# Prompt differential heads merged into the attention stage of a hybrid decoder step

## The diff under test

The differential heads become a generator that yields step by step, and one attention stage runs it beside the sample stream; the selective heads follow it in the same second stream. The heads now have one PSUM slot pair, one pair of probability slots and one output bank (2), and the head's normalisation is done once per block of four heads. The sample starts with ten wide units (`EARLY = 10`), then makes the indexer's two passes, then goes on. The sample's top-k starts behind the indexer and takes two rounds instead of one behind each output step. Several buffers move to free space: the sample's probabilities into the rows of the sample's mix and the prompt's top-k work space, its scores into the prompt's score buffer, its second key buffer and `bias_a` into `KTB`.

```diff
-def prompt_differential_stage(nc, io, M, K):
+def prompt_differential(nc, io, M, K, S):
+    steps = []
+    for n, (i, h) in enumerate(heads):
+        begun = h == 0 and i > 0
+        steps += [("L", n)] + [("R", i - 1)] * begun + [("E", n)] + [("M", i - 1)] * begun + [("T", n), ("V", n)]
+        if h == B_H - 1:
+            steps.append(("N", i))
+    steps += [("R", NB - 1), ("M", NB - 1)]
+    prob = M.X[:, 0:2, :]
+    pt = M.X[:, 2, :].rearrange("p (k q) -> p k q", q=P)
...
+    def pe(eng):
+        for what, n in steps:
+            if what == "L":
+                if n:
+                    eng.wait_ge(o_sq, n)
+                if turned_blocks(n):
+                    eng.wait_ge(m_read, turned_blocks(n))
...
+            elif what == "T":
+                eng.wait_ge(comb_done, n + 1)
+                for blocks in groups(n):
+                    for kb in blocks:
+                        last = nc.tensor.transpose(slot(0, kb * P, (kb + 1) * P), prob[:, 0, kb * P:(kb + 1) * P],
+                                                   K("ident"))
+                    last.then_inc(tr_done, 1)
...
+    def act(eng):
...
+            elif what == "V":
+                i, h = heads[n]
+                eng.wait_ge(pv_done, n + 1)
+                nc.scalar.copy(mix[:, i % 2, h * P:(h + 1) * P], M.PS[:, 2, 0:P])
+                nc.scalar.activation(osq[:], M.PS[:, 2, 0:P], ACT.Square, accum_out=oss[:, i % 2, h:h + 1]
+                                     ).then_inc(o_sq, 1)
...
+    def dve(eng):
...
+            elif what == "V":
+                M.top.rounds(link, share)
+            elif what == "N":
+                eng.wait_ge(o_sq, B_H * (n + 1))
+                nc.vector.scalar_tensor_tensor(oms[:, n % 2, :], oss[:, n % 2, :], 1.0 / (2 * HD), eps[:, n % 2, :],
+                                               ALU.mult, ALU.add).then_inc(o_ms, 1)
+            elif what == "R":
+                eng.wait_ge(o_rstd, n + 1)
+                for h in range(B_H):
+                    m = mix[:, n % 2, h * P:(h + 1) * P]
+                    last = nc.vector.scalar_tensor_tensor(m, m, ors[:, n % 2, h:h + 1], M.gain_sub[:], ALU.mult, ALU.mult)
...
-        order = beside(walk.steps, a_steps, lambda step: 1.0, lambda step: 1.0)
+        turn = [step[0] for step in walk.steps].index("i")
+        order = beside(walk.steps[:turn], b_steps, lambda step: 1.0, lambda step: 1.0)
+        order += beside(walk.steps[turn:], a_steps, lambda step: 4.0 if step[0] == "i" else 1.0, lambda step: 1.0)
...
             @block.tensor
             def _(pe):
-                run(s_pe(pe), a_pe(pe))
+                run(s_pe(pe), itertools.chain(b_pe(pe), a_pe(pe)))
...
 class Walk:
+    EARLY = 10
...
-        self.steps = []
-        for h in range(NCI):
-            self.steps += [("i", h, g, a) for g in range(2) for a in range(2)] + [("I", h)]
...
+            if n == self.pause:
+                self.steps += [("p", n), ("o", n)]
+                for h in range(NCI):
+                    self.steps += [("i", h, g, a) for g in range(2) for a in range(2)] + [("I", h)]
+                self.steps += keys
+            else:
+                self.steps += keys[:3] + [("p", n)] + keys[3:] + [("o", n)]
...
     def aside(self, u):
-        return u < self.first_a and u % 2 == 1
+        return self.EARLY < u < self.first_a and (u - self.EARLY) % 2 == 1
...
-                topk_slice(1)
+                topk_slice(2)
                 if walk.new(n):
...
-                        prompt_differential_stage(nc, io, M, K)
                         clear_semaphores(nc)
...
+                        attention_stage(nc, io, M, K)
```

More of the change, by code:

```diff
@@ L8 @@
+import itertools
 import math
@@ L935, in qki_sources @@
             return [M.nat[0:n, s, 0:128], M.nat[0:n, s, 128:256], ki]
-        return [M.kdi[:, h * P:(h + 1) * P] for h in range(4)] + [ki]
+        return [M.kdi[0:NS, h * P:(h + 1) * P] for h in range(4)] + [ki]
     def qki_targets(t, n, ps):
@@ new lines, in prompt_differential @@
+    steps = []
[5 more added lines that the diff above has]
+    steps += [("R", NB - 1), ("M", NB - 1)]
+    share = M.top.time_left() / N
+    prob = M.X[:, 0:2, :]
+    pt = M.X[:, 2, :].rearrange("p (k q) -> p k q", q=P)
+    mix = M.X[:, 3, :].rearrange("p (e n) -> p e n", e=2)
+    osq = M.X[:, 8, 0:P]
@@ new lines, in prompt_differential @@
+    negmax, psum_, rsum = S.sb("b_negmax", [P, 2]), S.sb("b_psum", [P, 2]), S.sb("b_rsum", [P, 1])
+    oss, eps, oms, ors = (S.sb(f"b_{n}", [P, 2, B_H]) for n in ("oss", "eps", "oms", "ors"))
+    b_loaded, v_loaded = S.sem("b_loaded"), [S.sem(f"b_v_loaded{x}") for x in range(2)]
+    (s_ready, max_done, s_used, comb_done, tr_done, pt_ready, pv_done, o_sq, o_ms, o_rstd, mix_done, mt_done, m_read,
+     chain, top_done) = (S.sem(f"b_{n}") for n in (
+         "s_ready", "max_done", "s_used", "comb_done", "tr_done", "pt_ready", "pv_done", "o_sq", "o_ms", "o_rstd",
+         "mix_done", "mt_done", "m_read", "chain", "top_done"))
@@ new lines, in slot, with groups, groups_before, turned_blocks @@
+    def slot(k, a, b):
+        return M.PS[:, 2 * k:2 * k + 2, :].rearrange("p b n -> p (b n)")[:, a:b]
+    def groups(n):
+        blocks = heads[n][0] + 1
+        return [list(range(a, min(a + 4, blocks))) for a in range(0, blocks, 4)]
+    def groups_before(n):
+        return sum(len(groups(m)) for m in range(n))
+    def turned_blocks(n):
+        return max(0, (n - 1) // B_H) if n else 0
+    def sync(eng):
+        eng.dma_start(M.bias_b, head_bias(M, A_H, 12)).then_inc(b_loaded, 16)
+        rows = io["p_b_v"][0, 0].rearrange("(t p) h d -> p t (h d)", p=P)
+        for x, (a, b) in enumerate(((0, 2), (2, NB))):
+            eng.dma_start(M.VB[:, a:b, :], rows[:, a:b, :]).then_inc(v_loaded[x], 16)
+        eng.wait_ge(s_ready, 2 * N)
@@ new lines, in finished @@
+    def finished(eng):
+        eng.wait_ge(o_sq, N)
+        eng.wait_ge(m_read, NB)
+        eng.wait_ge(top_done, 1)
+    def pe(eng):
+        for what, n in steps:
+            if what == "L":
+                i, h = heads[n]
+                nk = (i + 1) * P
+                if n:
+                    eng.wait_ge(o_sq, n)
+                if turned_blocks(n):
+                    eng.wait_ge(m_read, turned_blocks(n))
+                for a, b in parts(0, nk):
+                    for k in range(2):
+                        s = slice(64 * k, 64 * k + 64)
+                        nc.tensor.matmul(slot(k, a, b), M.QTB[s, h, i * P:(i + 1) * P], M.KTB[s, h, a:b],
+                                         start=True, stop=True)
+                if n == 0:
+                    eng.wait_ge(b_loaded, 16)
+                for k in range(2):
+                    near_bias(nc, K, slot(k, 0, nk), M.bias_b[:, h, :], nk).then_inc(s_ready, 1)
+            elif what == "T":
[6 more added lines that the diff above has]
+            elif what == "V":
+                i, h = heads[n]
+                if h == 0 and i in (0, 2):
+                    eng.wait_ge(v_loaded[i // 2], 16)
+                for x, blocks in enumerate(groups(n)):
+                    eng.wait_ge(pt_ready, groups_before(n) + x + 1)
+                    for kb in blocks:
+                        last = nc.tensor.matmul(M.PS[:, 2, 0:P], pt[:, kb, :], M.VB[:, kb, h * P:(h + 1) * P],
+                                                start=(kb == 0), stop=(kb == i))
+                last.then_inc(pv_done, 1)
+            elif what == "M":
+                eng.wait_ge(mix_done, n + 1)
+                if n < NB - 1:
+                    eng.wait_ge(s_used, 2 * (B_H * (n + 1) + 1))
+                for h in range(B_H):
+                    last = nc.tensor.transpose(M.PS[:, 3, h * P:(h + 1) * P], mix[:, n % 2, h * P:(h + 1) * P], K("ident"))
+                last.then_inc(mt_done, 1)
+            yield
@@ new lines, in act @@
+    def act(eng):
+        for what, n in steps:
+            if what == "E":
+                nk = (heads[n][0] + 1) * P
+                for k in range(2):
+                    eng.wait_ge(max_done, 2 * n + k + 1)
+                    nc.scalar.activation(prob[:, k, 0:nk], slot(k, 0, nk), ACT.Exp, bias=negmax[:, k:k + 1],
+                                         accum_out=psum_[:, k:k + 1]).then_inc(s_used, 1)
+            elif what == "T":
+                for x, blocks in enumerate(groups(n)):
+                    a, m = blocks[0], len(blocks)
+                    eng.wait_ge(tr_done, groups_before(n) + x + 1)
+                    nc.scalar.copy(pt[:, a:a + m, :], slot(0, a * P, (a + m) * P).rearrange("p (k q) -> p k q", k=m)
+                                   ).then_inc(pt_ready, 1)
+            elif what == "V":
+                i, h = heads[n]
+                eng.wait_ge(pv_done, n + 1)
+                nc.scalar.copy(mix[:, i % 2, h * P:(h + 1) * P], M.PS[:, 2, 0:P])
+                nc.scalar.activation(osq[:], M.PS[:, 2, 0:P], ACT.Square, accum_out=oss[:, i % 2, h:h + 1]
```

(223 more changed lines are left out.)

219 lines of the change are left out of this document (25 added, 194 removed).

## What the kernel has to compute

```python
def diff_core(q, k, v, qpos, kpos, bias_b, lam, lam_init, subln_g):
    logits = jnp.einsum('bqhcd,bkhcd->bhcqk', q, k) * (B_HEAD_DIM ** -0.5) + bias     # 4 heads, 2 halves c of 64
    p = jax.nn.softmax(jnp.where(causal, logits, -jnp.inf), axis=-1)
    w = p[:, :, 0] - lam * p[:, :, 1]
    o = jnp.einsum('bhqk,bkhe->bqhe', w, v)
    return rmsnorm(o, subln_g) * (1.0 - lam_init)

# prompt: diff_prompt(...) for 8 blocks of 128 queries, and dsa_prompt(...): the indexer picks 256 keys
#         for each query, then 8 heads attend to them
# sample: diff_sample(...) over 4096 cached keys and 4 new ones, read through a page table;
#         dsa_sample(...): indexer scores over the same 4100 positions, top 256, then attention
```

## Where the time went without the edit

| | before |
|---|---|
| median of 3 runs | 2606.39 us (2602.32 to 2607.87) |
| the profiled execution's own time | 2605.42 us |
| its span in the trace | 2603.6 us |
| TensorE matmul busy | 2339.0 us (90%) |
| VectorE busy | 1199.5 us (46%) |
| ScalarE busy | 685.0 us (26%) |
| GpSimd busy | 706.0 us (27%) |
| gathers' DMA queue (q0) | 176.19 MB, 19.9% of 16 engines |
| granted TensorE clock, mean | 0.959 of full speed |

### One profiled run, no edit

One profiled execution on the slowest core, in us unless ns is written; L12 is line 12 of the kernel. 1 busy time (PEld: TensorE's weight loads), 2 busy tenths in 40 slices (PEclk: granted clock), 3 DMA queues, 4 the chain that ended last, 5 costly groups with the idle time before them and its releaser, 6 DMA issues. The chain is left out here.

```text
span 2603.6 us, 32416 instructions
## 1 busy us (share of the span) xinstructions
PE 2339.0 (90%) x12393; PEld 1572.9 (60%) x12393; DVE 1199.5 (46%) x2502; ACT 685.0 (26%) x1688; POOL 706.0 (27%) x726
## 2 busy tenths in 40 slices
PE   6999997885788788878889898999999999999999
PEld 4644444563455455545544445548888888878887
DVE  4479996881366566654422212253443343370001
ACT  2321112553544354434511013311111111100000
POOL 1020121112465455546601010013222121242110
PEclk9999996997999899989999999999999999999999
DMA  4211101004799798756640104111111111123221
GB/s 133 73 59 70 42 1 41 1 1 146 252 342 339 245 331 309 256 166 179 189 164 1 50 31 162 38 62 34 49 34 50 40 44 50 33 54 84 71 63 42
DMA packets 148989, 281.74 MB, mean 108 GB/s; under 512 B 14741, under 2 KB 84292, under 8 KB 148836
## 3 DMA queue, kind: packets, MB, share of 16 engines
q0 software_dynamic: 49408, 176.19, 19.9%
q1 hardware_dynamic: 81140, 90.50, 10.7%
q10 hardware_dynamic: 18288, 12.98, 1.7%
HBM read 261.55 MB, written 17.94 MB: 107 GB/s over the span
## 5 line engine op out<-in xcount | busy, mean ns | idle before, releaser
L603 PE MATMUL PS<-region 128*128 128x512 f32 (+5 forms) x864 | 330.6, 538 | 4.2 <-DMA region<-w_in 4.2
L2583 PE MATMUL PS<-region,ffn_w 128*128 128x264 f32 x1408 | 323.3, 388 | 1.6 <-PEq L2034 1.6
L2583 PEld LDWEIGHTS PS<-region,ffn_w 128*128 128x128 f32 x1408 | 269.3, 191 | 48.6 <-issue 2.0
L603 PEld LDWEIGHTS PS<-region 128*128 128x128 f32 (+1 forms) x864 | 154.3, 183 | 166.5 <-issue 141.0
L1811 ACT COPY region<-PS 128x512 f32<-128x512 f32 x352 | 193.2, 592 | 211.6 <-PE PS L1692 128.2
L2583 PE MATMUL PS<-region,side 128*128 128x264 f32 x1056 | 243.3, 387 | 1.6 <-POOL side L2540 1.6
L2583 PEld LDWEIGHTS PS<-region,side 128*128 128x128 f32 x1056 | 198.9, 190 | 35.1 <-POOL side L2540 1.7
L847 DVE TENSOR_SCALAR_CACHE_REDUCE mask<-score,cand 128x384 bf16<-128x384 f32 (+2 forms) x198 | 181.5, 942 | 3.3
L1558 POOL DMA_INDIRECT region<-cache_b_v,gather_b x128 | 120.0, 938 | 90.8 <-PE PS L1775 53.4
L2538 POOL TENSOR_TENSOR side<-ffn_w 128x512 f32<-128x512 f32 x22 | 28.6, 1302 | 392.1 <-DMA ffn_w<-w_gate 199.3
L1775 PE MATMUL PS<-region,sa_pt 128*32 128x512 f32 (+1 forms) x1024 | 84.8, 461 | 27.2 <-DMA region<-cache_b_v,gather_b 22.4
(11 more groups left out here) (424 smaller groups left out, 4165.2 us busy)
## 6 DMA issues: line engine op xcount, KB each, us to landing
ffn_w<-w_gate SPq DMA_DIRECT2D x11, 1024.0 KB, 5.4
ffn_w<-w_up SPq DMA_DIRECT2D x11, 1024.0 KB, 5.4
region<-w_in SPq DMA_DIRECT2D x4, 2048.0 KB, 7.7
ffn_w<-w_down ACTq DMA_DIRECT2D x7, 704.0 KB, 5.6
region<-x_prompt ACTq DMA_DIRECT2D x8, 512.0 KB, 7.6
region<-x_prompt SPq DMA_DIRECT2D x8, 512.0 KB, 12.2
mem_keys<-cache_mem_k SPq DMA_DIRECT2D x8, 512.0 KB, 4.3
mem_values<-cache_mem_v SPq DMA_DIRECT2D x8, 512.0 KB, 8.0
```

Of the source, the lines that this page charges most:

```text
L603: last = nc.tensor.matmul(M.PS[0:n, s % 3, 0:chunks[j].width], XT[:, c, t * P:t * P + n], w[j % 2][:, c, 0:chunks[j].width], start=(c == 0 ...
L2583: last = nc.tensor.matmul(M.PS[:, bank, 0:TW], left[:, c, :], right[:, c, :], start=begin and c == 0, stop=(c == KH - 1), skip_group_check ...
```

## On the chip

| | before | after |
|---|---|---|
| median, 8 runs each | 2605.35 us (2598.33 to 2612.68) | 2765.37 us (2758.11 to 2769.91) |
| span of the profiled execution | 2603.6 us | 2765.4 us |
| TensorE matmul busy | 2339.0 us | 2414.5 us |
| VectorE busy | 1199.5 us | 1202.7 us |
| granted TensorE clock, mean | 0.959 | 0.926 |

A forecast was written before the change was run, and what follows sets the result against it. No single engine bounds it: TensorE is about 80% busy, the rest is chains. 325 + 322 + 62 + 240 = 949 us against 928 us, 21 us slower, shaded to 16: 2622 us, between 2572 and 2665 us.

The forecast's parts named there:

- The change removes almost no work, the rest is chains: Whole changed region: TensorE about 80% busy, DMA engines 0.86 in the long middle stretch, the rest chains; almost no work removed.
- The heads are 300 us of chain, the sample adds 25 us: 325 us: First stretch, 32 prompt heads beside ten wide units: single-buffered heads average 9.3 us, 300 us together, plus 25 us.
- The sample's steps that do not fit add some 25 us: First stretch: sample steps of the ten wide units that do not fit in the heads' gaps, some 25 us.
- The 22 wide units take 322 us, 10 of them for a VectorE near its limit: Third stretch: 22 units at 14.2 us plus 10 us; top-k at three rounds a unit brings VectorE near its limit.
- 62 us for the indexer's pass and 240 us for the narrow units: Second part of the attention stage: index pass taken as 62 us, narrow units as 240 us.
- 949 us against 928 us (418 to 1346): Changed region: four stretches sum to 949 us against 928 us before, so 21 us slower.
- the last step from 21 to 16: Whole sum: 21 us slower shaded to 16 us, since the chain has latencies counted from a pipelined stage.
- The strongest other side: the sample's matmuls fit into the heads' gaps, 33 us faster: First part 290 us at 80% busy, second 605 us, kernel 2573 us; chance of any faster result 0.33.

## Afterwards

### Why the prediction was wrong

The direction was right, and the size was not: 16 us slower were forecast, 160 us were measured, outside the range. The main cause is what the forecast named, that the 32 prompt heads lost their double buffers and became serial chains; with them put back into a stage of their own with two logit slots, and all else of the change kept, the kernel took 2664.3 us instead of 2765.4. The second cause is the sample's top-k on VectorE: with 62 of its 64 rounds left out the changed kernel took 2678.1 us, 87 us less, where the kernel before loses only 7.5 us by the same cut. With both undone the kernel took 2595.6 us against 2600.5 us of the kernel before without rounds.

The forecast split the changed region into four stretches: the 32 prompt heads with the first ten of the sample's 32 wide units beside them, the indexer's pass, the other 22 wide units, and the 16 narrow units. Point by point:

- **The change removes almost no work, the rest is chains.** Right. VectorE is busy 1202.7 us against 1199.5; TensorE gained 75 us of busy time, for the same 12393 matmuls at a lower clock.
- **The heads are 300 us of chain, the sample adds 25 us: 325 us.** This is the first step that failed, by 62 us: it took 387 us. The chain was sized from durations of the old stage, where TensorE was busy 81% of the time and its clock stood mostly at the upper level. In the chain TensorE waits for VectorE and ScalarE in each head, and the granted clock falls. The heads run alone, with no sample step between them, took 369 us at a clock of 0.62. With matmuls added in the gaps, work that nobody needs, the clock was 0.98 and they took 331 us, of which some 39 us are the added matmuls' own, an estimate from how long they held up the transposes. That leaves about 292 us. So the 300 us was a fair sum at a clock that the new form does not get; its price was in no term.
- **The sample's steps that do not fit add some 25 us.** Ten units beside the heads lengthened them from 369 to 387 us. They also raised the clock, from 0.62 to 0.79, so that 18 us is a net of both. That it is near 25 us is luck, for the 25 us were meant beside a chain at the upper clock. Compared with the 331 us at a clock of 0.98, what the sample's steps add together with the clock still lost is at least 56 us.
- **The 22 wide units take 322 us, 10 of them for a VectorE near its limit.** This is the second step that failed, by 88 us: they took 410 us. The 10 us were put on as if only VectorE's sum counted. VectorE was busy 255 of 410 us (62%), against 268 of 453 us (59%) for the 32 units before, where the rounds cost 7.5 us. What differs is what stands behind the rounds: behind each output step come two rounds of 2.5 us, then the maximum that the next exponential needs, and then one round more. ScalarE waited 21 times for that maximum, 65.7 us in all, and TensorE waited for copies up to 6.9 us. With the rounds out, ScalarE's wait was 18.5 us and the stretch took 325 us at a DMA share of 0.84 instead of 0.68, which is the 322 us of the forecast. That the rounds cost it is shown; that their place and not their number does is read from the timeline, and no run separates the two.
- **62 us for the indexer's pass and 240 us for the narrow units.** 75 and 207 us were measured; the two together are 20 us less than forecast, and take back part of the other two errors. 325 + 322 + 62 + 240 = 949 was the sum, 387 + 410 + 75 + 207 = 1079 the measurement.
- **949 us against 928 us (418 to 1346).** The old end was read too late: the first matmul of the output projection behind the stage starts at 1335.9 us, so the old region is 918 us long. By its own terms the sum meant about 31 us slower, not 21; and the last step from 21 to 16 went the wrong way, for the chain came out longer and not shorter than sized.
- **The strongest other side: the sample's matmuls fit into the heads' gaps, 33 us faster.** The first half is nearly what happened: ten units cost the heads 18 us net. With the heads in their new form but alone ahead of the sample the kernel took 2852.2 us, so running the units beside them gave 87 us back. But the new form itself costs 188 us: with the old stage in the same place it was 2664.3 us, and the heads alone grew from 182 to 369 us. 87 us do not pay for that, and 101 us are left.

The account closes: the heads back in their stage 101 us, the rounds out behind that another 69 us (2664.3 to 2595.6), less the 7.5 us that the rounds cost before, is 162 us of 160. In the other order it is 87 us for the rounds and 82 us for the heads, so the two causes share some 18 us.

### What to carry to other kernels

Two streams merged step by step hide one stream's work in the other's gaps, but not the chain itself: if the merge costs the double buffers, time the single-buffered chain first, and set it against what the merge can hide (here 188 us more for the chain, 87 us hidden). Size such a chain at the clock that its own gaps will leave it, not at the clock of the dense stage from which its durations come. Price filler work on an engine by what stands behind it in the program's order, not by its share of busy time: rounds that cost 7.5 us behind 32 units cost 69 to 87 us when packed behind 22.

### What the runs showed of the hardware

More work made a stretch shorter: with 180 extra matmuls of 128 x 512 in the gaps of the heads, TensorE's clock rose from 0.59 (first 302 us) to 0.98, the median 128 x 128 transpose fell from 421 to 273 ns, and the stretch went from 369 to 331 us, the kernel from 2852.2 to 2819.8 us. In the old stage TensorE waited too, 15% of the time from 480 to 570 us, but none of its listed waits there is longer than 0.8 us, and its clock stayed at 1.00. In the heads run alone, where the clock stood at 0.59, it waited for the combination for 1.9 us (128 keys) to 5.3 us (1024 keys) in most heads.
